# Reordering the front of a hybrid decoder block: the first tokens' chain and loads ahead of state-space side work

### What is the reference?

```python
mod = silu(c) @ w_ada + b_ada                       # 6 sections of 2048
sh1, sc1, g1, sh2, sc2, g2 = split(mod, 6)
h = rmsnorm(x, norm1_g) * (1 + sc1) + sh1
q, k, v, u, gate_a, gate_s = split(h @ w_in + b_in)  # 1024, 256, 256, 512, 2048, 2048
attn = sliding_window_attention(q, k, v, sinks, bias)   # window 128, 16 query and 4 key heads
y = Re(C x_t) + D u_t,  x_t = Abar x_{t-1} + Bbar u_t   # 32 groups, 64 complex states each
z = gelu(y);  z = z * sigmoid(z @ w_glu + b_glu)
merged = sigmoid(gate_a) * (attn @ w_attn_proj) + sigmoid(gate_s) * (z @ w_ssm_proj)
x = x + g1 * (merged @ w_out)
h2 = rmsnorm(x, norm2_g) * (1 + sc2) + sh2
x = x + g2 * (relu(h2 @ w_ff1) ** 2 @ w_ff2)
out = rmsnorm(x, final_g)
```

### Which lines change?

- The first tokens' units (x 0 to 3) get their norm chain, scaling and K, V and u projections in front of the second pre chunk's `stage_a`, its evictions and the last block; these are placed between and behind them.
- Tree levels 3 and 4 of the first chunk are interleaved with the chain, 5 and 6 follow h of units 0 and 1. Levels 1 to 6 take all 16 groups in one instruction; level 0 keeps two halves.
- The scaling of pre unit 4 moves behind the states of the first chunk on both engines.
- The FIR, WC and WA stores and the load of `xlast` move behind x loads in the queue of SyncE.
- The main states of pass 0 follow the Q groups m = 0 and 1 instead of 1 and 2.
- `up1` and `sql` get other addresses; the shift sums use bank 4 for bank 0.

```diff
@@ buffers
-    up = [buf("up%d" % i, RC + (24576, 16384)[i], [128, 4, 1024], BF16) for i in range(2)]
+    up = [buf("up%d" % i, (RC + 24576, XQ)[i], [128, 4, 1024], BF16) for i in range(2)]
-    sql = buf("sql", T0, [128, 16, 128], F32)
+    sql = buf("sql", RC, [128, 16, 128], F32)
+    tre16 = buf("tre16", T0 + 23552, [128, 2, 2, 16, 32], F32)
@@ sync queue
             if n == 3:
-                e.wait_ge(d_setup.sem, d_setup.at(("FIR", 3, 1)))
-                e.dma_start(out=FIR_d, in_=flat(FIRb, 4)).then_inc(fir_out.sem, fir_out.up(0, 16))
                 e.wait_ge(d_rot.sem, d_rot.at(0))
                 e.dma_start(out=ROT_d, in_=flat(rotb, 4)).then_inc(rot_out.sem, rot_out.up(0, 16))
-            if n == 6:
-                e.wait_ge(mm_z.sem, mm_z.at((("pre", 0), 3)))
-                load(xlast[:], dram["xl"], xl_in, 0)
-                e.wait_ge(a_wa.sem, a_wa.at((3, 1)))
-                e.dma_start(out=WA_d, in_=flat(WA[0], 5)).then_inc(wa_out.sem, wa_out.up(0, 16))
@@ for n in range(4): x loads
-            if n == 0:
+            if n == 1:
                 e.wait_ge(d_wc.sem, d_wc.at("all"))
                 e.dma_start(out=WC_d, in_=flat(WCb, 5)).then_inc(wc_out.sem, wc_out.up(0, 16))
+                e.wait_ge(mm_z.sem, mm_z.at((("pre", 0), 3)))
+                load(xlast[:], dram["xl"], xl_in, 0)
+                e.wait_ge(d_setup.sem, d_setup.at(("FIR", 3, 1)))
+                e.dma_start(out=FIR_d, in_=flat(FIRb, 4)).then_inc(fir_out.sem, fir_out.up(0, 16))
+        e.wait_ge(a_wa.sem, a_wa.at((3, 1)))
+        e.dma_start(out=WA_d, in_=flat(WA[0], 5)).then_inc(wa_out.sem, wa_out.up(0, 16))
@@ TensorE
         spread(("p", 7), dgx, 2, (a_rsb, ("p", 7)))
-        t.wait_ge(d_up.sem, d_up.at((7, 1)))
-        stage_a(("pre", 1), 0, 0, up[1])
-        partial(("last", ), sql, 128)
-        stage_a(("pre", 1), 0, 1, up[1])
-        cols(("last", ), 1)
-        stage_a(("pre", 1), 0, 2, up[1])
-        spread(("last", ), dgx, 1, (a_rsb, ("last", )))
-        stage_a(("pre", 1), 0, 3, up[1])
         partial(("m", 0), sqb[0], 256)
         cols(("m", 0), 2)
+        partial(("m", 1), sqb[1], 256)
+        spread(("m", 0), dgx, 2, (a_rsb, ("m", 0)))
+        cols(("m", 1), 2)
+        spread(("m", 1), dgx, 2, (a_rsb, ("m", 1)))
         shift_through()
-        spread(("m", 0), dgx, 2, (a_rsb, ("m", 0)))
-        partial(("m", 1), sqb[1], 256)
-        cols(("m", 1), 2)
-        shift_states()
-        last_block()
-        spread(("m", 1), dgx, 2, (a_rsb, ("m", 1)))
         for n in range(2):
             h_ready(0, n)
...
         v_group(0, 1)
+        shift_states()
+        partial(("m", 3), sqb[3], 256)
+        t.wait_ge(d_up.sem, d_up.at((7, 1)))
+        stage_a(("pre", 1), 0, 0, up[1])
+        cols(("m", 3), 2)
+        stage_a(("pre", 1), 0, 1, up[1])
+        spread(("m", 3), dgx, 2, (a_rsb, ("m", 3)))
+        stage_a(("pre", 1), 0, 2, up[1])
+        stage_a(("pre", 1), 0, 3, up[1])
         for m in range(4):
             fm_group("u", 0, m, 0, (a_u, (0, m, 0)))
             if m == 0:
-                partial(("m", 3), sqb[3], 256)
-                cols(("m", 3), 2)
+                partial(("last", ), sql, 128)
             if m == 1:
-                spread(("m", 3), dgx, 2, (a_rsb, ("m", 3)))
+                cols(("last", ), 1)
...
         for m in range(4):
             fm_group("u", 0, m, 1, (a_u, (0, m, 1)))
+            if m == 1:
+                last_block()
...
-                    if 1 - p <= m < 3 - p:
-                        c = (m - 1 + p) * 2 + hf
+                    if m < 2:
+                        c = m * 2 + hf
@@ tree_level (VectorE)
-            for g0 in (0, 8):
-                g_ = slice(g0, g0 + 8)
+            ng, scratch = (8, tre) if s_ == 0 else (16, tre16)
+            for g0 in range(0, 16, ng):
+                g_ = slice(g0, g0 + ng)
@@ pre units (VectorE; ScalarE alike)
                 for c in range(4):
                     z_out(("pre", 0), 0, c)
+                scale_half(4)
                 scale_half(5)
                 tree_level(0, 0)
                 continue
...
-            if n + 2 < 8:
+            if n + 2 < 8 and n != 2:
                 scale_half(n + 2)
             up_out(n)
-        for s_ in range(3, 7):
-            tree_level(0, s_)
-        carry(0, False)
         diag(("p", 7), 2, rt[1], dgx)
+        tree_level(0, 3)
         make_mod(0, 5)
...
         up_out(7)
...
         diag(("m", 0), 2, rt[0], dgx)
+        tree_level(0, 4)
+        v.wait_ge(a_rsb.sem, a_rsb.at(("m", 0)))
+        scaled(0, 0, xst[0], rsb[0][:])
+        diag(("m", 1), 2, rt[1], dgx)
+        v.wait_ge(wc_out.sem, wc_out.at(0))
+        h_kc(0)
+        v.wait_ge(a_rsb.sem, a_rsb.at(("m", 1)))
+        scaled(0, 1, xst[1], rsb[1][:])
+        h_kc(1)
+        for s_ in range(5, 7):
+            tree_level(0, s_)
+        carry(0, False)
```

More of the change, by code:

```diff
@@ L502, in pool @@
                     load(("u", p, j), dram["w_u"][j], mm_p, ("u", p, 2 * j + 1, 1))
-            load(("k", p), dram["w_k"], mm_p, ("k", p, 1, 1))
-            load(("v", p), dram["w_v"], mm_p, ("v", p, 3))
+            load(("k", p), dram["w_k"], mm_p, ("k", p, 1, 1) if p else ("k", 0, "l"))
+            load(("v", p), dram["w_v"], mm_p, ("v", p, 3) if p else ("v", 0, "l"))
             for j in range(4):
@@ L511, in pool @@
             if p == 0:
-                g.wait_ge(a_rsb.sem, a_rsb.at(("m", 3)))
-                g.wait_ge(d_xr.sem, d_xr.at((0, 3, 3)))
-                g.wait_ge(mm_bc.sem, mm_bc.at(("m", 3)))
+                g.wait_ge(a_rsb.sem, a_rsb.at(("last", )))
+                g.wait_ge(d_xr.sem, d_xr.at(("last", 3)))
+                g.wait_ge(mm_bc.sem, mm_bc.at(("last", )))
             else:
@@ L690, in shift_through @@
             t.wait_ge(d_cv.sem, d_cv.at("shb"))
-            fill(0, (d_cv, "cvb"))
+            fill(4, (d_cv, "cvb"))
             for c in range(4):
@@ L694, in shift_through @@
                 for kc in range(16):
-                    mm = t.matmul(pb[0][:, 2 * c:2 * c + 2], lhsT=ring[i][:, kc, (c % 2) * 128:(c % 2 + 1) * 128], rhs=shb[:, kc, :],
+                    mm = t.matmul(pb[4][:, 2 * c:2 * c + 2], lhsT=ring[i][:, kc, (c % 2) * 128:(c % 2 + 1) * 128], rhs=shb[:, kc, :],
                                   start=kc == 0, stop=kc == 15)
@@ L799, in pe @@
             k_group(0, a, 1)
+        spread(("last", ), dgx, 1, (a_rsb, ("last", )))
         for n in range(2, 4):
@@ L1157, in act @@
                 rstd(("p", 3), 2, rsb[1][:])
-                square_p(4)
                 a.wait_ge(rot_out.sem, rot_out.at(0))
@@ L1161, in act @@
                     z_out(("pre", 0), 0, c)
+                scale_half(4)
+                square_p(4)
                 scale_half(5)
@@ L1172, in act @@
         row(0, 5)
[L1173 to L1180, removed]
         a.wait_ge(x_in[0].sem, x_in[0].at((0, 0)))
         square4(("m", 0), xst[0], sqb[0])
-        z_out(("pre", 1), 0, 2)
-        rstd(("last", ), 1, rsbl[:])
-        z_out(("pre", 1), 0, 3)
+        rstd(("p", 7), 2, rsb[1][:])
         part_out(("m", 0), 256)
@@ L1193, in act @@
         a.wait_ge(d_mod.sem, d_mod.at(0))
[L1194 to L1197, removed]
         a.wait_ge(wc_out.sem, wc_out.at(0))
@@ L1212, in act @@
         h_out(0)
+        a.wait_ge(d_up.sem, d_up.at((7, 1)))
         rstd(("m", 1), 2, rsb[1][:])
[L1214 to L1220, removed]
         h_out(1)
-        a.wait_ge(mm_p.sem, mm_p.at(("v", 0, "l")))
         a.wait_ge(x_in[0].sem, x_in[0].at((0, 2)))
@@ L1232, in act @@
         square4(("m", 3), xst[1], sqb[3])
+        part_out(("m", 3), 256)
+        a.wait_ge(d_tree.sem, d_tree.at(0))
+        z_out(("pre", 1), 0, 0)
+        root7(("m", 3), 2, rt[1])
+        z_out(("pre", 1), 0, 1)
+        rstd(("m", 3), 2, rsb[1][:])
+        z_out(("pre", 1), 0, 2)
+        z_out(("pre", 1), 0, 3)
+        a.wait_ge(xl_in.sem, xl_in.at(0))
+        square4(("last", ), xlast, sql)
+        h_out(2)
+        a.wait_ge(fir_out.sem, fir_out.at(0))
         u_out(0, 0, 0, bank())
-        part_out(("m", 3), 256)
-        root7(("m", 3), 2, rt[1])
-        h_out(2)
+        part_out(("last", ), 128)
         u_out(0, 1, 0, bank())
-        rstd(("m", 3), 2, rsb[1][:])
-        u_out(0, 2, 0, bank())
+        root7(("last", ), 1, rt[0])
         h_out(3)
-        u_out(0, 3, 0, bank())
+        for m in range(2, 4):
+            u_out(0, m, 0, bank())
         for a2 in range(2):
             k_out(0, a2, 1, bank())
-        na += 2
-        for m in range(4):
+        rstd(("last", ), 1, rsbl[:])
+        for kc in range(8):
+            a.wait_ge(d_xr.sem, d_xr.at(("last", kc // 4)))
+            ins = a.activation(out=hl[:, kc, :], in_=xlast[:, kc, :], func=AF.Identity, bias=mo(0)[:, kc:kc + 1], scale=gm1[:, kc:kc + 1])
+        ins.then_inc(a_h.sem, a_h.up("last"))
+        na += 2
+        for m in range(2):
+            u_out(0, m, 1, bank())
```

(59 more changed lines are left out.)

### What did one profiled run look like?

How to read it: one execution, slowest core, us unless ns; L and a number is a source line. 1 busy time by engine, 2 the same in 40 slices (tenths; PEclk the granted TensorE clock), 3 DMA queues, 4 the chain that set the end, 5 groups by cost and what they waited for, 6 DMA issues and landing times.

```text
span 3229.4 us, 51503 instructions; the slowest of 8 cores (3212.5 to 3229.4 us)
## 1 busy us (share of the span) xinstructions
PE 3004.4 (93%) x16812; PEld 1437.6 (45%) x16812; DVE 2152.2 (67%) x4405; ACT 967.1 (30%) x2125; POOL 201.4 (6%) x332
## 2 busy tenths in 40 slices
PE   2566999999999999999999999999999999999996
PEld 1454444444444444444444545454444444444442
DVE  7666776557455677767778476567454777677687
ACT  2445246551144213021132135551132022130221
POOL 1510000000000000000000000000000000000000
PEclk9878999999999999999999999999999999999998
DMA  9982766988986544444455962426433444544444
GB/s 191 215 230 75 144 136 133 162 144 186 178 159 122 110 91 89 82 92 87 84 131 98 238 115 54 79 46 149 95 64 69 88 85 85 92 85 86 92 83 126
DMA packets 60544, 377.06 MB, mean 117 GB/s; under 512 B 6016, under 2 KB 14208, under 8 KB 25088
## 3 DMA queue, kind: packets, MB, share of 16 engines
q0 software_dynamic: 37584, 267.67, 47.7%
q1 hardware_dynamic: 22704, 106.11, 10.3%
HBM read 613.09 MB, written 28.31 MB: 199 GB/s over the span
## 4 chain that ended last, share of the span: by engine, by line
PE 81%; DMA 6%; DVE 6%; ACT 3%; issue 3%; DVEq 0%; POOL 0%; ACTq 0%; SPq 0%; POOLq 0%
PE pb L963 41%; PE pb L886 12%; PE pb L1016 9%; PE pb L618 5%; PE pb L930 3%; DMA ring_a<-w_ada 2%; PE pb L934 2%; DMA xst<-xp 1%; DMA xq<-x 1%; PE pb L636 1%; PE pb L845 1%; PE pb L897 1%; PE pb L908 1%; PE pb L847 1%; DMA ring<-w 1%
## 5 line engine op out<-in xcount | busy, mean ns | idle before, releaser
L886 PE MATMUL pb<-h,ring 128*128 128x512 bf16 x2048 | 464.1, 380 | 0.0
L1455 DVE SCALAR_TENSOR_TENSOR xr<-pb,mod,xr 128x512 f32<-128x512 f32 x320 | 239.3, 748 | 184.1 <-PE pb L1016 132.0
L886 PEld LDWEIGHTS pb<-h,ring 128*128 128x128 bf16 x2048 | 199.4, 98 | 240.6 <-issue 1.8
L1447 DVE TENSOR_TENSOR A<-rl 128x512 bf16<-128x512 f32 x160 | 110.7, 692 | 225.6 <-ACT rl L1390 122.5
L1447 DVE TENSOR_TENSOR rl<-pb,rl 128x512 f32<-128x512 f32 x224 | 154.2, 688 | 131.4 <-PE pb L963 122.4
L963 PE MATMUL pb<-A,ring 128*128 128x512 bf16 x1024 | 233.0, 380 | 8.2 <-DVE rl L1447 4.8
L1383 ACT ACTIVATE rl<-pb 128x512 f32<-128x512 f32 x112 | 66.4, 593 | 565.8 <-PE pb L963 565.7
L963 PE MATMUL pb<-A,wsum 128*128 128x512 bf16 x1024 | 231.9, 379 | 2.6 <-DVE xr L1455 2.5
L963 PE MATMUL pb<-sum,ring 128*128 128x512 bf16 x1024 | 232.9, 379 | 0.3 <-DVE sum L1447 0.3
L1016 PE MATMUL pb<-hh,ring 128*128 128x512 bf16 x1024 | 226.8, 380 | 6.4 <-ACT hh L1343 6.4
L1447 DVE TENSOR_TENSOR wsum<-ring 128x1024 bf16<-128x1024 bf16 x336 | 228.8, 682 | 2.3 <-DMA ring<-w 2.3
(11 more groups left out here) (327 smaller groups left out, 4319.8 us busy)
## 6 DMA issues: line engine op xcount, KB each, us to landing
ring<-w POOLq DMA_DIRECT2D x128, 1024.0 KB, 8.2
ring_a<-w_ada POOLq DMA_DIRECT2D x48, 1024.0 KB, 14.7
xst<-xp SPq DMA_DIRECT2D x8, 2048.0 KB, 17.3
ring<-w_ga POOLq DMA_DIRECT2D x16, 1024.0 KB, 10.3
ring<-w_gs POOLq DMA_DIRECT2D x16, 1024.0 KB, 10.8
xr<-x SPq DMA_DIRECT2D x8, 2048.0 KB, 16.0
ring<-w_o POOLq DMA_DIRECT2D x16, 1024.0 KB, 13.7
out<-xr SPq DMA_DIRECT2D x32, 512.0 KB, 7.3
```

The costliest lines, as they stand in the source:

```text
L886: mm = t.matmul(pb[s_ % 2][:], lhsT=ring[i][:, kc, mc * 128:(mc + 1) * 128], rhs=h[p][:, kc, hf * 512:(hf + 1) * 512], start=kc == 0, stop ...
L1447: return v.tensor_tensor(out=out, in0=in0, in1=in1, op=op)
L1455: return v.scalar_tensor_tensor(out=out, in0=in0, scalar=sc, in1=in1, op0=op0, op1=op1)
```

### What were the times without the change?

| | |
|---|---|
| median of 3 runs | 3225.76 us (3221.59 to 3442.6) |
| profiled execution | 3231.24 us; span of its slowest core 3229.4 us |
| TensorE matmul busy | 3004.4 us (93%) |
| VectorE busy | 2152.2 us (67%) |
| ScalarE busy | 967.1 us (30%) |
| TensorE in the 40 slices | 2 5 6 6 and then 9 in nearly all |
| DMA in the 40 slices | 9 9 8 2 and then 3 to 9 |

### What happened to the run time?

Run time went down by 0.61%.

The changed kernel takes 3205.19 us (median of 5, 3202.14 to 3207.95) against 3224.51 us before: a ratio of 0.9939, with a 95% interval of 0.9928 to 0.995, or 19 us.

A forecast was written before the change was run, and what follows sets the result against it. TensorE is nearly always busy behind 350 us, so only the front's losses, bounded by queue order, can be earned. 40 less 16, plus 5: about 29 to 32 us off 3225.8, giving 3195 us, range 3177 to 3215.

The forecast's parts named there:

- The two gains: First K group about 40 us sooner, and the scan's end no longer costing some 4 to 6 us.
- the first gain: Front, up to the first K group: it starts about 40 us sooner, near 250 instead of 290.37.
- the second gain: Main states begin one pair of Q groups sooner, so the scan's end stops costing some 4 to 6 us.
- the first term: The 40 us by which the first K group was to start sooner, near 250.
- the danger: Store that must land ahead of h queues behind the second x load; could use up the gain, about 3232 us.
- Unit 4's scaling behind the states: Front, near 164 us: states fill the load wait; unit 4's projections start some 12 to 15 us sooner, DMA allowing.
- Moving 5 to 6 MB behind the x loads: SyncE's queue: matrix stores and other loads behind the first x loads bring those forward, about 20 us at 218 GB/s.
- Given back, 14 to 18 us: Four state blocks with evictions, the last tile's sums and its block now among dense projections: some 14 to 18 us lost.
- the scan's end ... stops costing some 4 to 6 us: Scan's end now behind the Q groups, as main states begin one pair sooner: some 4 to 6 us saved.
- The merged tree levels save about 6 us of VectorE, mostly off the path: Tree levels on VectorE: merging them saves about 6 us there, mostly off the path.

### Why was the prediction right in direction and too high in size?

Forecast: 3195 us, 29 to 32 us sooner. Measured: 3205.2, 19 us sooner. The direction and most of the sum held. The two gains came out at 36 us for 40 and at 1 for 5; one source named for the first gain gave nothing, and the second gain left a wait for a load out.

**The main cause: the first tokens' norm chain no longer stands behind the tree levels, the states and the last block, and its loads no longer behind stores.** On the median core the first K group (the products for K of the first tokens), where TensorE becomes dense, starts at 254.4 us instead of 290.4. With the old order of the SyncE queue put back into the changed kernel it starts at 268.7, and the ratio to the kernel before goes from 0.9939 to 0.9979. So about 22 of the 36 us come from the order of the engines and 14 from that of the loads. In the time it is the other way round: the work moved behind the K group gives 17 of the 22 us back, so the engines' order alone is worth 0.2% (0.9979, an interval from 0.9955 to 1.0002), and the loads add 0.4%, or 13 us. The two are not independent: with the WC and WA stores alone moved behind the x loads in the kernel before, the K group moved by 2 us and the ratio was 0.9995 (0.9985 to 1.0006). Which of the engines' moves (the tree levels, the states or the last block) gives how much of the 22 us was not taken apart.

- *"I estimate that the first K group starts about 40 us sooner, near 250."* It was 36 us, at 254.4. The 4 us were the first term mis-sized. In the changed kernel ScalarE still stands up to 2.6 us before the second x load (no wait on three of the 8 cores) and about 2.5 us on most cores before the WC store, which has to land before h is written over its source. That these waits make up the 4 us is not shown. That store was named as the danger; the wait for it is some 2.5 us and not the whole gain.
- *Unit 4's scaling behind the states brings the projections 12 to 15 us forward, "as far as DMA allows".* The projections of unit 4 (earlier tokens) came 9.4 us sooner and the step to a gain failed: this part alone gave a ratio of 1.0005 (0.9984 to 1.0026), with the first K group at 292.4, and taking it out of the changed kernel cost nothing (0.9922, 0.9893 to 0.995). Alone, the time passed into a wait of 15.20 us before unit 7's load, behind `xlast` and the WA store (0.46 us on the same core before). The 17.40 us of idle TensorE in the profile before looked like the largest prize in the front and was worth nothing: another wait for a load took its place. That the K group still came out near the forecast, with one of its named sources giving nothing, was partly luck.
- *Moving 5 to 6 MB behind the x loads brings them about 20 us forward.* At the 218 GB/s that the forecast used, 5 to 6 MB are 23 to 28 us, so its sum was already rounded down. The second tile's squares ran 15.6 us sooner than with the old queue (232.43 against 248.03 on core 0). On the order within SyncE's queue: the Trainium skill, "DMA: Bandwidth & Descriptors", section "Queues, rings and completion order", says that on each DMA engine the descriptors of one issuing engine's row are consumed in ring order. The trace agrees: in the changed kernel the WC store, `xlast` and the FIR store, issued one behind the other, landed in that order, at 242, 247 and 251 us (core 3). `xlast` (1 MB), right behind the WC store, needed 31.5 us to land, against 7.3 us before (core 6).
- *Given back, 14 to 18 us.* The number held: 16.8 us. The distance from the first K group to the first score block grew from 128.9 to 145.7 us, as the second chunk's states, the last tile's sums and the last block now run among dense products. But 4.51 us of it, on all 8 cores, are a wait of TensorE for VectorE's V evictions, which none of the named terms holds; in that the number was lucky.
- *"the scan's end ... stops costing some 4 to 6 us".* This step failed because it left out a load. The scan does end 25 us sooner (400 against 425 on the profiled cores), and ScalarE's wait for VectorE behind it fell from 7.9 to 2.6 us, the 5 us of the forecast. Yet the stretch from the first attention scores to the first FIR block lasted nearly as long as before, 19.9 us against 20.8. Behind the scan SyncE loads the second half's tokens (xt), and ScalarE, in order, stands before their first squares with the attention's exponentials behind it: 6.0 us on the median core before, 9.3 after, as the load took 14.8 us to its first use instead of 9.8. With the first three of these loads issued ahead of the scan's end, the stretch fell to 14.3 us on all cores, and the ratio to the kernel before was 0.9915 (0.9887 to 0.9943), an interval that overlaps the changed kernel's. The expected gain was there and most of it went into a longer wait for a load that the scan's own semaphore releases.
- *"The merged tree levels save about 6 us of VectorE, mostly off the path".* For one chunk the saving is of that size: the tree's instructions of both chunks are busy 64.4 us, and 77.9 with the levels in halves again (core 3). Off the path it was not quite. With the halves the first score block starts 5.1 us later: the first main states (those of the core's own tokens) then wait 3.5 us for the tree's end, which stood 1.0 us ahead of them when merged, and TensorE waits 1.92 us for a V eviction in its midst. In the time it can't be seen: 3207.6 us, 0.9936 (0.9917 to 0.9956) against 0.9939.

Added up with the measured terms: 36.0 less 16.8, plus 1, is 20 us; the whole kernel gave 19. The forecast had 40, 16 and 5.

### What carries over to other kernels?

A long wait in the profile is worth only what the next load behind it allows. Before counting it, read when the following loads of the same queue land, and what bytes stand ahead of them: here a wait of 17 us vanished and one of 15 us came up three units later. When a chain is pulled forward, look at what its end releases: a load that this end issues comes sooner too, but the time until it lands has less work in front of it to hide behind (here a wait of 6 us grew to 9), and an engine that works in order passes that wait on to everything behind it. Reordering the engines and reordering the loads were worth 36 us together at the first dense product; two of the stores moved alone were worth 2.

### What was not expected of the hardware?

What VectorE needs for an element of the tree depends on how far apart the elements lie. VectorE at levels 0, 1 and 2 of the first chunk after, core 3:

```profile
174.68 0.68 DVE L1452 TENSOR_TENSOR tre<-Z,scr 128x512 f32<-128x512 f32 x1
...
196.30 1.13 DVE L1452 TENSOR_TENSOR tre<-Z,scr 128x512 f32<-128x512 f32 x1
...
211.82 0.61 DVE L1452 TENSOR_TENSOR tre<-Z,scr 128x256 f32<-128x256 f32 x1
```

And level 1 in halves, before, core 6:

```profile
206.82 0.63 DVE L1447 TENSOR_TENSOR tre<-Z,scr 128x256 f32<-128x256 f32 x1
```

The same 512 elements take 0.68 us when they lie 8 bytes apart (level 0 reads every second value) and 1.13 us at 16 bytes apart (level 1), and the halves of 256 take 0.63 each, nearly the same per element. At 32 bytes (level 2, 256 elements) it is 0.61 us, no slower than at 16, although its rows are half as long: past 16 bytes neither the distance nor the row's length costs more. So at level 1 the merge saves only 0.13 us of each pair, and at the shortest level, where a pair at 128x8 takes 0.17 us each and the merged 128x16 0.18 once, 0.16: it saves about the same fixed part of an instruction at every level. The Trainium skill, "SBUF — State Buffer", section "Door 1: The DMA port swizzle", speaks of lines of 16 bytes, which want at least two accesses each for full rate. The trace agrees: 8 bytes apart gives two accesses to a line, 16 bytes apart one, and there the rate per element falls to about 0.6.
